# Dealing the weight casts of a hybrid decoder layer's prologue out over GpSimd's table work, and two groups of loads on another queue

### What is the reference?

```python
h = rms_norm(x, norm1_g)
proj = h @ w_in                                  # q, k, v, S5 input u, two merge gates
attn_out = attend(rope(q), rope(k), v, sinks)    # sliding window of 128
lb_re, lb_im, bb_re, bb_im = s5_discretize(lam_re, lam_im, log_dt, b_re, b_im)
# h_t = lambda h_(t-1) + B u_t ;  y = Re(C h) + D u ; gelu, sigmoid GLU
merged = sigmoid(gates[..., :D]) * (attn_out @ w_branch_attn) + sigmoid(gates[..., D:]) * (ssm_out @ w_branch_ssm)
x = x + merged @ w_out
h2 = rms_norm(x, norm2_g)
x = x + (silu(h2 @ w_ffn_gate) * (h2 @ w_ffn_up)) @ w_ffn_down
y = rms_norm(x, norm_f_g)
```

### What was edited?

Casts wait on GpSimd until the constants and the S5 input weights have landed; eight are then issued, and four more when the first four are complete. The rest are dealt out: six to each of the four B parts (three between its operations, three behind it), one to each of the six phasor steps, three behind each of the four pairs of tile 0's row normalisations, and the last two at the end. No cast waits for an earlier one after the first twelve, and the later waits and the casts inside tile 0's feed-forward are gone. The four loads of tile 1's rows, with the two norm vectors `g2t` and `gft`, move to SyncE's queue ahead of the table stores, and the four loads of tile 0's residual rows move to SyncE's queue ahead of its load number 13; both sets have semaphores to match.

```diff
@@ -869,11 +869,6 @@
             cols = 1024 if n in (home["fd", 0, 5], home["fd", 1, 5]) else 2048
             e.dma_start(out=wcast[n][:, 0:cols], in_=wst[n][:, 0:cols]).then_inc(S["cast%d" % (n // 4)], 16)
 
-        def paced_casts(e, n):
-            if n % 4 == 0:
-                e.wait_ge(S["cast%d" % (n // 4 - 1)], 64)
-            cast(e, n); cast(e, n + 1)
-
         def pro_pool(e):
             def tt(o, a, b, how, name):
                 if count[name]:
@@ -886,10 +881,13 @@
                 b_r = bbR[:, 4 * q:4 * q + 4, :].unsqueeze(2).broadcast_to([128, 4, 16, 16])
                 b_i = bbI[:, 4 * q:4 * q + 4, :].unsqueeze(2).broadcast_to([128, 4, 16, 16])
                 tt(B1, b_r, lpr, ALU.mult, "bparts"); tt(B2, b_i, lpi, ALU.mult, "bparts")
+                cast(e, 12 + 6 * q)
                 if q:
                     ps_full(e, ("wb", 4 * q - 1))
                 tt(BPR, B1, B2, ALU.subtract, "bparts")
+                cast(e, 13 + 6 * q)
                 tt(B1, b_i, lpr, ALU.mult, "bparts"); tt(B2, b_r, lpi, ALU.mult, "bparts")
+                cast(e, 14 + 6 * q)
                 tt(BPI, B1, B2, ALU.add, "bparts")
 
             def phasor(n):
@@ -900,24 +898,29 @@
                 tt(w1, UTR[:, :, 0:n], endi, ALU.mult, "phasor"); tt(w2, UTI[:, :, 0:n], endr, ALU.mult, "phasor")
                 tt(UTI[:, :, n:2 * n], w1, w2, ALU.add, "phasor")
 
-            for n in range(6):
+            e.wait_ge(S["const_in"], 48)
+            e.wait_ge(S["wu_in"], 32)
+            for n in range(8):
                 cast(e, n)
             e.memset(KD[:, :, 0:7, :], 0.0).then_inc(S["zeros"], 1)
+            e.wait_ge(S["cast0"], 64)
+            for n in range(8, 12):
+                cast(e, n)
             e.wait_ge(S["powers"], mark.powers)
             e.wait_ge(S["disc"], mark.bb)
             for q in range(4):
                 b_part(q)
-                cast(e, 6 + 2 * q); cast(e, 7 + 2 * q)
+                for n in range(15 + 6 * q, 18 + 6 * q):
+                    cast(e, n)
             e.wait_ge(S["phasor0"], 2)
-            for n in (1, 2, 4, 8, 16, 32):
-                phasor(n)
+            for i in range(6):
+                phasor(1 << i)
+                cast(e, 36 + i)
             e.tensor_copy(out=Rtab, in_=R8.unsqueeze(2).broadcast_to([128, 16, 64])).then_inc(S["table"], 1)
             e.wait_ge(S["table"], 1)
             e.memset(Rtab[:, :, 0], 0.0).then_inc(S["table"], 1)
-            for n in range(14, 24):
-                cast(e, n)
-
-        sem("xsm_in", *["x1_in%d" % j for j in range(5)], *["y_out%d" % j for j in range(5)], *["w_in%d" % i for i in range(8)], "const2_in",
+
+        sem("xsm_in", "x1_first", *["x1_in%d" % j for j in range(5)], *["y_out%d" % j for j in range(5)], *["w_in%d" % i for i in range(8)], "const2_in",
             "init", "st_one", "sq1", "rms1", "rin", "xn2", "xT1", "qkc", "rope", "kwin_f", "qT", "kslot", "mx", "exp", "den", "pn", "pt", "attn",
             "gate", "mix", "res", "sq2", "rms2", "h2T", "th", "hT", "down", "sqf", "rmsf", "yn", "kv_out",
             "smp_kv", "smp_ld", "kst", "smx", "sex", "spn", "spt", "sat", "sa",
@@ -1141,6 +1144,19 @@
 
         mk = {}
 
+        def next_x(e):
+            for key in first_attn(1):
+                e.wait_ge(S["xn2"], ring_no[("XT",) + x_before(x_no[key])] + 1)
+                e.dma_start(out=xs_f[key[1]], in_=xrow(row0_at(key))).then_inc(S["x_in%d" % key[1]], 16)
+            for dst, src in ((g2t, g2b), (gft, gfb)):
+                e.dma_start(out=dst, in_=src).then_inc(S["const2_in"], 16)
+
+        def first_residual(e):
+            ps_full(e, ("V2", 0, 3))
+            e.wait_ge(S["wb_out"], 32)
+            for j in range(4):
+                e.dma_start(out=x1_rows(j), in_=xrow(j * 128)).then_inc(S["x1_first"], 16)
+
         def main_sp(e):
             pro_sp(e)
             for n, key in enumerate(wkeys):
@@ -1148,16 +1164,16 @@
                     own_x(e)
                     ps_full(e, "kv0")
                 elif n == 5:
+                    next_x(e)
                     pro_sp_tables(e)
+                elif n == 13:
+                    first_residual(e)
                 elif key == ("wb", 1, 0):
                     e.wait_ge(S["wb_out"], 32)
                 elif key == ("fg", 2, 6):
                     e.wait_ge(S["kwin_f"], mk["kwin_smp"])
                     e.dma_start(out=kws_o[:, 127, :], in_=kvf2[0][0:NS, 0:128]).then_inc(S["smp_kv"], 16)
                     e.dma_start(out=vws_o[:, 127, :], in_=kvf2[0][0:NS, 128:256]).then_inc(S["smp_kv"], 16)
-                if n == 11:
-                    for dst, src in ((g2t, g2b), (gft, gfb)):
-                        e.dma_start(out=dst, in_=src).then_inc(S["const2_in"], 16)
                 if key == ("fd", 2, 1, 4):
                     e.wait_ge(S["smp"], mark.hn)
                     e.dma_start(out=sres_o, in_=s1).then_inc(S["smp_out"], 16)
@@ -1182,8 +1198,6 @@
             e.wait_ge(S["w_in%d" % slot], wparts[key])
             return WR[slot]
 
-        LATE_CASTS = [(48,), (50,), (52,), (54,)]
-
         def main_pool(e):
             def row_norm(b, kv):
                 sl = slice(4 * kv, 4 * kv + 4)
@@ -1201,20 +1215,14 @@
             for j in range(4):
                 row_norm(j, 0)
                 row_norm(j, 1)
-                for n in range(24 + 3 * j, 27 + 3 * j):
+                for n in range(42 + 3 * j, 45 + 3 * j):
                     cast(e, n)
+            for n in (54, 55):
+                cast(e, n)
 
             def residual(ti, j):
                 e.dma_start(out=x1_rows(j)[0:NS if j == 4 else 128, :], in_=xrow(TOK if j == 4 else ti * 512 + j * 128)).then_inc(S["x1_in%d" % j], 16)
 
-            ps_full(e, ("V2", 0, 3))
-            e.wait_ge(S["wb_out"], 32)
-            for j in range(4):
-                residual(0, j)
-            for key in first_attn(1):
-                x_load(key)
-            for n in range(36, 48, 2):
-                paced_casts(e, n)
             for ti in range(4):
                 if ti < 2:
                     for key in first_attn(ti + 2)[0:4]:
@@ -1246,9 +1254,6 @@
                             ps_full(e, "usT")
                             e.dma_start(out=h0r, in_=sre_l).then_inc(S["h0_in"], 16)
                             e.dma_start(out=h0i, in_=sim_l).then_inc(S["h0_in"], 16)
-                        if ti == 0:
-                            for n in LATE_CASTS[i]:
-                                paced_casts(e, n)
                 if ti == 1:
                     e.dma_start(out=kws_o[:, 0:127, :], in_=kwin[:, 1:128, :]).then_inc(S["win_out"], 16)
                     e.dma_start(out=vws_o[:, 0:127, :], in_=vwin[:, 1:128, :]).then_inc(S["win_out"], 16)
@@ -1530,7 +1535,10 @@
                 for (g0, rows, j) in tsubs(ti):
                     for hf in range(2):
                         ps = ps_full(e, ("o", ti, j, hf))
-                        e.wait_ge(S["x1_in%d" % j], 16 if j == 4 else 16 * (ti + 1))
+                        if ti:
+                            e.wait_ge(S["x1_in%d" % j], 16 if j == 4 else 16 * ti)
+                        else:
+                            e.wait_ge(S["x1_first"], 64)
                         xv = x1_rows(j)[0:rows, hf * 512:(hf + 1) * 512]
                         did(e.scalar_tensor_tensor(out=xv, in0=ps[0:rows, :], scalar=0.5, in1=xv, op0=ALU.mult, op1=ALU.add), "res")
                         freed["o", ti, j, hf] = ("res", count["res"])
@@ -1696,7 +1704,7 @@
                 if key[1] == 4:
                     e.wait_ge(S["xsm_in"], 16)
                 else:
-                    e.wait_ge(*((S["xa_in%d" % (n % 4)], 16 * (n // 4)) if ti_of(key) else (S["x_in%d" % n], (80, 80, 64, 64)[n])))
+                    e.wait_ge(*((S["xa_in%d" % (n % 4)], 16 * (n // 4 - 1)) if ti_of(key) > 1 else (S["x_in%d" % (n % 4)], (80, 80, 64, 64)[n % 4] + 16 * ti_of(key))))
                 if key == (0, 0):
                     e.wait_ge(S["st_one"], 3)
                 squares_done(e)
```

### Where does the old version spend its time?

The page is one execution under the profiler, slowest core; times in us unless marked ns, Lnnn a source line. Parts: engine busy times, 40 slices in busy tenths (PEclk is TensorE's granted clock), DMA queues, the critical chain, the costliest instruction groups (busy, mean ns, idle before and its releaser), DMA issues.

```text
span 1340.4 us, 23071 instructions; the slowest of 8 cores (1326.0 to 1340.4 us)
## 1 busy us (share of the span) xinstructions
PE 1019.3 (76%) x7218; PEld 583.0 (43%) x7294; DVE 711.1 (53%) x1356; ACT 491.1 (37%) x1022; POOL 201.6 (15%) x216
## 2 busy tenths in 40 slices
PE   0356573440665999898999989869999897879994
PEld 0133461220222664343466444326544446648842
DVE  0684787750233445765554685545366865444432
ACT  0648432430323444216364411526354225332201
POOL 1054466330001021101001110101121001000000
PEclk9978785565778999899999999889999988989998
DMA  8757238999999657656653465546343345424421
GB/s 102 224 126 191 64 74 155 135 125 129 267 174 167 226 152 154 178 182 207 216 173 127 147 167 183 205 150 131 132 145 119 120 153 187 159 88 134 150 87 65
DMA packets 61428, 203.36 MB, mean 152 GB/s; under 512 B 17488, under 2 KB 18928, under 8 KB 60288
## 3 DMA queue, kind: packets, MB, share of 16 engines
q1 hardware_dynamic: 48416, 146.25, 34.2%
q0 software_dynamic: 12896, 55.63, 24.7%
HBM read 220.52 MB, written 43.19 MB: 197 GB/s over the span
## 4 chain that ended last, share of the span: by engine, by line
PE 56%; DVE 15%; DMA 9%; issue 8%; ACT 5%; another core or an unknown queue 4%; DVEq 1%; POOL 1%; SPq 0%; ACTq 0%; POOLq 0%
PE ps L2336 20%; PE ps L2301 10%; PE ps L2386 8%; DMA arena<-wcast 5%; DVE arena L451 4%; PE vv L2049 3%; PE ps L2314 3%; DMA arena<-cim_l 2%; PE ps L2370 2%; PE vv L2156 2%; DVE arena L1337 1%; ACT arena L1775 1%; ACT arena L1968 1%; PE vv L2134 1%
## 5 line engine op out<-in xcount | busy, mean ns | idle before, releaser
L2336 PE MATMUL ps<-arena 128*128 128x512 bf16 (+1 forms) x1726 | 314.8, 342 | 3.5 <-issue 1.4
L2336 PEld LDWEIGHTS ps<-arena 128*128 128x128 bf16 x1760 | 171.9, 99 | 134.5 <-issue 9.8
L2301 PE MATMUL ps<-arena 128*128 128x512 bf16 (+1 forms) x788 | 156.7, 355 | 87.6 <-DMA arena<-wcast 59.9
L2301 PEld LDWEIGHTS ps<-arena 128*128 128x128 bf16 x800 | 80.9, 102 | 157.8 <-issue 102.3
L2386 PE MATMUL ps<-arena 128*128 128x512 bf16 (+1 forms) x622 | 143.6, 389 | 5.0 <-DVE arena L1592 3.2
L1558 DVE SCALAR_TENSOR_TENSOR arena<-arena,ps 128x512 f32<-128x512 f32 (+1 forms) x110 | 64.1, 583 | 108.0 <-ACT arena L1893 105.8
L1893 ACT ACTIVATE arena<-ps 128x512 f32<-128x512 f32 (+1 forms) x110 | 56.7, 515 | 163.4 <-PE ps L2336 159.2
L1193 POOL TENSOR_TENSOR arena<-arena 128x1024 bf16<-128x1024 f32 x32 | 61.4, 1921 | 343.1 <-DVE arena L1350 343.1
L1506 DVE SCALAR_TENSOR_TENSOR arena<-arena,ps 128x512 f32<-128x512 f32 (+1 forms) x40 | 23.4, 584 | 151.9 <-PE ps L2301 110.8
L2386 PEld LDWEIGHTS ps<-arena 128*128 128x128 bf16 (+1 forms) x638 | 62.6, 100 | 82.2 <-issue 13.4
L1592 DVE SCALAR_TENSOR_TENSOR arena<-ps,arena 128x512 f32<-128x512 f32 (+1 forms) x92 | 60.9, 687 | 68.0 <-PE ps L2386 51.4
(11 more groups left out here) (278 smaller groups left out, 1454.2 us busy)
## 6 DMA issues: line engine op xcount, KB each, us to landing
arena<-wcast SPq DMA_DIRECT2D x238, 512.0 KB, 4.8
wcast<-wst POOLq DMA_DIRECT2D x54, 512.0 KB, 23.8
arena<-xo POOLq DMA_DIRECT2D x28, 512.0 KB, 11.2
y<-arena POOLq DMA_DIRECT2D x16, 512.0 KB, 3.0
arena<-xp SPq DMA_DIRECT2D x14, 512.0 KB, 3.9
arena<-w_u SPq DMA_DIRECT2D x1, 2048.0 KB, 37.6
arena<-xo SPq DMA_DIRECT2D x4, 512.0 KB, 10.6
wcast<-arena SPq DMA_DIRECT2D x4, 512.0 KB, 5.2
```

Source lines behind the costliest of these rows:

```text
L2301: ins = e.matmul(ps[:, 0:n], lhsT=w[:, kc, dc], rhs=x[:, kc, c0:c0 + n], start=(kc == 0), stop=(kc == nk - 1))
L2336: ins = e.matmul(ps[:, 0:n], lhsT=w[:, kc, ff * 128:(ff + 1) * 128], rhs=h2T[:, kc, lc:lc + n], start=(kc == 0), stop=(kc == 7))
```

### How long did it take before?

| what | before |
|---|---|
| median of 3 runs | 1351.33 us |
| profiled execution, its own time | 1341.98 us |
| its span on the slowest core (cores 1326.0 to 1340.4 us) | 1340.4 us |
| TensorE busy | 1019.3 us, 76% of the span |
| VectorE, ScalarE, GpSimd busy | 711.1, 491.1, 201.6 us |
| hardware queue (SyncE's): 146.25 MB | 34.2% of 16 DMA engines' span |
| software queue (GpSimd's): 55.63 MB | 24.7% |
| TensorE idle before the merge's matmuls (L2301) | 87.6 us, of it 59.9 us behind weight loads |

### What did the forecast say?

In the first third the bound was to move from the head chain to the DMA engines; filling 61 us of idle plus some 10 us of gaps gave 1351 - 71 = 1280 us, range 1245 to 1316.

### Faster or slower?

Run time went up by 0.96%.

The change made the kernel about 1% slower. Against runs of the kernel before on the same chip the ratio is 1.0096, 95% interval 1.0064 to 1.0127; the two runs that it rests on took 1362.62 and 1363.63 us, against 1351.18 us before (median of 4). The other two runs, 1424.82 and 1427.01 us, are left out, since the cores of one die ran them at a lower clock and some 60 us longer, as happens in some executions of either kernel. The profiled execution took 1363.63 us (before 1341.98 us), with a span of 1362.1 us (before 1340.4 us).

The account below looks back on a forecast made before the run.

Parts of the forecast that it names:

- the 25 forecast: At the start: casts issued after the first loads bring the small parameters some 25 us sooner.
- 61 us of idle: Table and projection work: DMA engines idle 15, 25 and 21 us in three stretches, to be filled with casts.
- casts 71 us sooner: Ahead of tile 0's feed-forward: filling idle DMA time brings the last casts 71 us forward, the term ending last.
- The sum: Whole kernel: 1351 - 71 = 1280 us, with nothing behind 451 us changed.
- 71 us of idle DMA time: Ahead of the feed-forward: 61 us of idle plus some 10 us of smaller gaps, filled by casts.
- The way to the other side that was named: Unpaced casts starve SyncE's queue; x, tables and merge weights come late; near 1360 us; chance within 2%: 0.06.
- 36 us from 400.09 us: Ahead of the feed-forward: TensorE stands still 35.56 us from 400.09 us because casts come due late.
- The bound of 109 us: Up to the feed-forward: TensorE alone would allow it 25 + 48 + 36 = 109 us sooner.

Follow-up runs that it names:

- the two holds: The changed kernel with casts 8 to 35 held until the own rows of x landed, casts 36 to 55 until the table round trips landed; ratio 1.0086.

### Why was the prediction wrong?

**What was right.** Without casts before them the first loads bring the parameters sooner: the first projection matmul ran at 25.9 us instead of 55.7 us, 30 us against the 25 forecast. The idle DMA time in the table work was filled: in the three stretches from 67, 134 and 168 us, 61 us of idle became 18 us, though mostly while the compute engines stood still. The casts did come forward: the 48th, the last that the kernel before had ahead of tile 0's feed-forward, was issued at 320 instead of 410 us, and all but a rest of 7 packets had landed by 375 us. And nothing behind the start of that feed-forward changed: 889.3 us before, 890.0 us after.

**The step that failed: that casts 71 us sooner bring the feed-forward 71 us sooner.** The sum took 71 us of idle DMA time as filled for good and the work ahead of the feed-forward as unchanged. Neither held. Up to the feed-forward the DMA engines were idle for 91 us before and 86 us after, 5 us less instead of 71; and they were busy for 360 us before and 386 us after, 26 us more instead of none. That makes the 21 us by which the feed-forward began later, 472.1 instead of 451.1 us, and with it the measured loss.

**The busy time: eight casts that had been free.** In the kernel before only 48 casts stood ahead of that feed-forward; the last eight were issued at 472 to 548 us, inside it, beside spare DMA time. The change put all 56 ahead, 72.39 MB instead of 68.71 MB, at the same mean rate (153 and 152 GB/s). The 5.4% more make 24 us on 451 us, an estimate, against the 26 us of added busy time. This is the main cause of the measured loss as the trace adds it up. No run moved the eight casts alone, so their part is not measured by itself, and that the two numbers lie so close is in part luck: among the kernels with all 56 casts ahead, the same 72.39 MB kept the engines busy for 383 to 406 us.

**The idle time was moved, not removed.** The casts in flight held up SyncE's loads, so that the merge began at 399.8 us instead of 344.0 us. Before, twelve casts ran beside merge and output projection, whose 107 us had a DMA share of 0.97. With the change every cast had landed by then, and these steps ran in 72 us almost without a stall, but with the DMA engines at 0.50. A start 56 us later and a stretch 35 us shorter make the 21 us again.

**What the runs showed in its place.** Leaving the last twenty casts out of the changed kernel moved the feed-forward 39 us forward (ratio to the kernel before 0.9817), after which the normalisations of tile 0 set it; so cast traffic held it, and not the order of the work on the compute engines. With casts held back so that x, the own rows of x and the table trips got through sooner, but with all 56 still ahead of the feed-forward, the kernel stayed 0.9% slower than before (ratio 1.0086, feed-forward at 463.2 us). The same kernel with its last twenty casts put back in place and pace, twelve beside the merge in groups of four and eight inside the feed-forward, took 1322.5 us, 2.5% less than the kernel before (ratio 0.9752); its feed-forward began 38 us sooner, at 425.2 us. Of these 38 us, 20 are less busy time of the DMA engines (378 instead of 398 us) and 18 less idle time (47 instead of 65 us). How they divide between the eight casts, the groups of four, and a wait of 45 us for the table stores that the holds had put on GpSimd ahead of tile 0's normalisations was not tried and stays open; the normalisations behind that wait began 12 us sooner without it. The idle time that the prediction wanted filled can thus be gained for the most part, 44 of 91 us, with eight casts left behind and few in flight.

**The way to the other side that was named.** Unpaced casts starving SyncE's queue, ending near 1360 us, came in full, and the time as well, within 4 us; the chances, 91 in 100 for faster by over 2% and 6 in 100 for within 2%, gave it far too little. From 37 to 110 us SyncE got 10.1% of the DMA engines, and the chain waited 82, 38 and over 100 us for x, own rows and tables. That this hit the time so closely does not make it the whole cause. With cast packets of 4 KB instead of 32 KB SyncE's share was 33.0% and TensorE's longest wait for x 26 us, and the feed-forward came only 10 us sooner. With the two holds and the small packets together it came 19 us sooner, at 453.5 us (ratio 0.9932), still with all 56 casts ahead. In these runs most of a wait that was taken away came back at the next load. The rows for the starving were in the profile before the change: the loads of the two norm vectors, issued at 216 us while 22 casts were issued from 214 to 276 us, took 113 and 120 us to land, against 3.9 us for a block of x with few casts in flight.

**Smaller slips.** The forecast had TensorE standing still for 36 us from 400.09 us. That is the length of a piece of the chain, which names a load; in it TensorE was idle for 15 us:

```profile
411.77 6.25 PE L2314 MATMUL ps<-arena 128*128 128x512 bf16 x16 [10.03 <-DMA arena<-wcast]
...
435.78 5.28 PE L2049 MATMUL vv<-arena 128*128 128x256 bf16 x24 [5.01 <-DMA arena<-wcast]
```

The bound of 109 us that used it did not enter the sum. GpSimd's later waits for earlier casts, which the change removes, were five and not four.

**Where the range was off.** It reached from 1245 to 1316 us around 1280 us, and none of it allowed for casts that had been free where they stood.

### What carries over to other kernels?

Before moving background transfers into idle DMA time, count what stands ahead of the next deadline, in megabytes, before and after: filling idle time gains less, or nothing, when more is put ahead of the deadline, and a transfer that sat in spare time behind it is best left there. Keep few large-packet transfers in flight while the critical path loads anything on another queue, and keep some back for the stretch where compute outlasts the loads. When three different waits are removed and the time stays, look at the sum of the work, as busy and idle time of the engines up to the deadline. And when a transfer is held back by a wait on a compute engine's queue, check what else stands behind that wait.

### What did the runs show of the hardware?

Where both had work, two queues on the same DMA engines shared them by packets, not by bytes: 456 packets each in 73 us, of 16 KB and 3 KB on the mean, gave shares of 89.8% and 10.1%. The casts' data went in packets of 32 KB, each with one of 4 bytes beside it. Setting the rows of a DRAM tensor 64 elements further apart, with the same bytes, cut the data packets to 4 KB and gave 66.7% and 33.0%; such a packet then held its engine 0.51 us (0.667 x 73 us x 16 / 1513) instead of 4.6 us, a tenth less per byte. Here too the Trainium skill's round between queues, in "DMA: Bandwidth & Descriptors", section "Queues, rings and completion order", agrees with the counts of this case: 456 and 456 are equal, 1702 and 1469 nearly.

A DMA share near 1 says little on the rate: from 67 to 100 us, almost only casts moved 119 GB/s at a share of 0.99, while the loads and casts beside the merge of the kernel before moved 203 GB/s at 0.97. A cast is counted there with the 0.5 MB that it writes.
